# The opening of a gated stream encoder with its first weights in 128-column transfers, and the opening work put in another order

**Profile.** How to read it: one execution, slowest core, us unless ns; L and a number is a source line. 1 busy time by engine, 2 the same in 40 slices (tenths; PEclk the granted TensorE clock), 3 DMA queues, 4 the chain that set the end, 5 groups by cost and what they waited for, 6 DMA issues and landing times.

```text
span 806.3 us, 12766 instructions; the slowest of 8 cores (804.6 to 806.3 us)
## 1 busy us (share of the span) xinstructions
PE 789.7 (98%) x3965; PEld 385.7 (48%) x4034; DVE 490.7 (61%) x794; ACT 275.7 (34%) x463; POOL 130.1 (16%) x302
## 2 busy tenths in 40 slices
PE   8999999999999999999999999999999999999996
PEld 4666448444444444444444444444444444444442
DVE  3678447658555855477555855477555855477435
ACT  4452325243423333342424333342424333342222
POOL 4765002130103000210103000210103000210001
PEclk9999999999999999999999999999999999999999
DMA  8999773750151503241151403241141403253002
GB/s 208 166 170 168 163 181 49 229 194 2 27 131 52 157 2 74 84 154 55 28 131 53 156 2 69 89 157 54 27 131 53 157 1 72 86 136 126 2 6 105
DMA packets 50059, 78.72 MB, mean 98 GB/s; under 512 B 31917, under 2 KB 32045, under 8 KB 49738
## 3 DMA queue, kind: packets, MB, share of 16 engines
q1 hardware_dynamic: 44838, 61.51, 25.9%
q0 software_dynamic: 5152, 16.39, 12.0%
q10 hardware_dynamic: 4, 0.01, 0.0%
HBM read 66.93 MB, written 18.50 MB: 106 GB/s over the span
## 4 chain that ended last, share of the span: by engine, by line
PE 93%; DMA 2%; issue 1%; DVE 1%; ACT 0%; POOL 0%; POOLq 0%; DVEq 0%; SPq 0%; ACTq 0%
PE ps L404 56%; PE ps L479 14%; PE ps L471 7%; PE ps L463 7%; PE ps L601 6%; DMA Win<-w_in 2%; PE ps L437 1%; DMA xr<-xp 1%; PE ps L394 0%; DVE ZB L844 0%; DVE s_bf L851 0%; PE ps L448 0%; PE ps L499 0%; POOL stats L1092 0%; DVE GB L833 0%
## 5 line engine op out<-in xcount | busy, mean ns | idle before, releaser
L404 PE MATMUL ps<-hT,Win 128*128 128x512 bf16 (+1 forms) x2252 | 481.9, 367 | 3.8 <-DMA Win<-w_in 1.0
L404 PEld LDWEIGHTS ps<-hT,Win 128*128 128x128 bf16 x2304 | 223.9, 98 | 240.0 <-issue 2.1
L914 DVE TENSOR_TENSOR SL<-ps,SL 128x512 f32<-128x512 f32 (+1 forms) x72 | 47.7, 662 | 143.3 <-PE ps L463 143.1
L1089 POOL TENSOR_SCALAR stats<-stats 128x1 f32<-128x1 f32 (+1 forms) x103 | 25.0, 243 | 606.8 <-ACT junk L632 287.4
L479 PE MATMUL ps<-Wo,mg 128*128 128x512 bf16 x496 | 109.8, 379 | 0.8
L697 ACT ACTIVATE SL<-ps 128x512 f32<-128x512 f32 (+1 forms) x72 | 41.3, 573 | 144.1 <-PE ps L404 134.5
L479 PEld LDWEIGHTS ps<-Wo,mg 128*128 128x128 bf16 x512 | 50.1, 98 | 60.2
L934 DVE TENSOR_TENSOR xr<-ps,xr 128x512 f32<-128x512 f32 x68 | 46.2, 689 | 45.2 <-PE ps L479 45.2
L471 PE MATMUL ps<-s_bf,Wb 128*128 128x512 bf16 x255 | 65.6, 379 | 0.3 <-DVE s_bf L851 0.2
L463 PE MATMUL ps<-fa,Wa 128*128 128x512 bf16 x256 | 65.7, 379 | 0.0
L700 ACT ACTIVATE SU<-ps 128x512 f32<-128x512 f32 (+1 forms) x72 | 41.3, 573 | 62.8 <-PE ps L404 62.7
(11 more groups left out here) (118 smaller groups left out, 543.1 us busy)
## 6 DMA issues: line engine op xcount, KB each, us to landing
xr<-xp SPq DMA_DIRECT2D x64, 512.0 KB, 8.5
yp<-xr SPq DMA_DIRECT2D x32, 512.0 KB, 2.7
Win<-w_in POOLq DMA_DIRECT2D x16, 512.0 KB, 13.3
Wo<-w_o POOLq DMA_DIRECT2D x2, 1024.0 KB, 12.2
Wa<-w_a POOLq DMA_DIRECT2D x4, 256.0 KB, 32.2
Wb<-w_b POOLq DMA_DIRECT2D x4, 256.0 KB, 33.6
xr<-xs SPq DMA_DIRECT2D x2, 512.0 KB, 7.1
ys<-xr SPq DMA_DIRECT2D x2, 512.0 KB, 3.2
```

Source lines behind the costliest of these rows:

```text
L404: ins = pe.matmul(out=b[:, 0:t.cols], lhsT=win_w(kc, c0), rhs=t.hT[:, kc, :], start=(kc == 0), stop=(kc == 7))
L914: dve.tensor_tensor(out=sa, in0=bank_of["ya", ti, j][:, 0:n], in1=sa, op=ALU.mult).then_inc(*ma_sb.inc((ti, j)))
```

**Timings so far.**

| what | before |
|---|---|
| time, median of 3 runs | 807.86 us (807.71 to 808.63) |
| time of the profiled execution | 807.79 us |
| its span on the slowest core | 806.3 us |
| TensorE busy | 789.7 us, 98% of the span |
| VectorE, ScalarE, GpSimd busy | 61%, 34%, 16% |
| TensorE's share of the chain that ended last | 93% |
| DMA share of that chain | 2% for `Win<-w_in`, 1% for `xr<-xp` |
| DMA engines busy from 10 to 90 us | 0.92 to 1.06 of full in every 10 us |

**Reference program.**

```python
def _layer(x, prev_pool, pos0, sgu_chunk, norm_g, w_in, w_pool, pool_scale, ln_g, ln_b, w_s, b_s, w_a, w_b, w_o):
    h = _rmsnorm(x, norm_g)
    proj = h @ w_in                    # 1024 -> 4608
    a, g_a, u, v, g_b, r_a, r_b = jnp.split(proj, idx, axis=-1)
    pa = _pool_mix(a, prev_pool, pos0).reshape(B, L, N_POOL_GROUPS, POOL_GROUP)
    pa = jnp.einsum('blgc,gcd->blgd', pa, w_pool).reshape(B, L, D_POOL) * pool_scale
    y_a = (jax.nn.silu(g_a) * pa) @ w_a
    v_hat = _layernorm(v, ln_g, ln_b)
    y_b = (jax.nn.silu(g_b) * _spatial_gate(u, v_hat, w_s, b_s, sgu_chunk)) @ w_b
    merged = jax.nn.sigmoid(r_a) * y_a + jax.nn.sigmoid(r_b) * y_b
    return x + merged @ w_o, a, v_hat
```

**Modification.**

`w_in` lies in blocks of 128 columns in SBUF, and the columns of v and the first two groups of g_b and u come in as halves (128 columns each) instead of blocks of 256. The bytes before the first u are asked for in the same order, save that `consts` now stands behind u's halves instead of before u. `consts` gets three columns of padding. TensorE multiplies v of the first two tiles in parts of 128 columns: the first part of sub-tiles 0 and 1 stands ahead of the transposes of sub-tile 2, and parts 1 and 2 ahead of those of sub-tile 3. One fill is left out. The small products `bs`, `tails` and fold(0) stand earlier on TensorE, VectorE and ScalarE, `wsum` a little later, and two products gu(., 2) earlier on VectorE. The later tiles compute the same with new index expressions.

```diff
-        Win = sb("Win", [P, 18, 8, 256], BF16)
+        Win = sb("Win", [P, 36, 8, P], BF16)
...
-            def v_half(ti, s, h):
+            def v_part(ti, s, q):
                 t, b = tiles[ti], bank_of["v", ti, s]
-                landed(win_in[C_V // 256 + h])
+                if ti == 0:
+                    pe.wait_ge(*hT_sb[0, s])
+                landed(win_in[C_V // P + q])
                 for kc in range(8):
-                    ins = pe.matmul(out=b[:, h * 256:(h + 1) * 256], lhsT=t.hT[:, kc, s * P:(s + 1) * P],
-                                    rhs=Win[:, C_V // 256 + h, kc, :], start=(kc == 0), stop=(kc == 7))
-                return ins
+                    ins = pe.matmul(out=b[:, q * P:(q + 1) * P], lhsT=t.hT[:, kc, s * P:(s + 1) * P],
+                                    rhs=Win[:, C_V // P + q, kc, :], start=(kc == 0), stop=(kc == 7))
+                if q == 3:
+                    ins.then_inc(*v_ps.inc((ti, s)))
...
-            transposes((0, 0), 2)
-            transposes((0, 1), 2)
-            transposes((0, 2), 2)
-            for s in range(2):
+            transposes((0, 0), 1)
+            transposes((0, 1), 3)
+            for s in range(4):
                 bank("v", 0, s, at=s)
-                pe.wait_ge(*hT_sb[0, s])
-                v_half(0, s, 0)
+            v_part(0, 0, 0)
+            v_part(0, 1, 0)
+            transposes((0, 2), 1)
+            for q in (1, 2):
+                v_part(0, 0, q)
+                v_part(0, 1, q)
             transposes((0, 3))
-            bank("v", 0, 2, at=2)
-            pe.wait_ge(*hT_sb[0, 2])
-            v_half(0, 2, 0)
-            v_half(0, 0, 1).then_inc(*v_ps.inc((0, 0)))
-            bank("v", 0, 3, at=3)
-            pe.wait_ge(*hT_sb[0, 3])
-            v_half(0, 3, 0)
-            for s in range(1, 4):
-                v_half(0, s, 1).then_inc(*v_ps.inc((0, s)))
+            for q in range(3):
+                v_part(0, 2, q)
+            for s in range(3):
+                v_part(0, s, 3)
+            for q in range(4):
+                v_part(0, 3, q)
             transposes((1, 0))
...
-            load_win(C_V)
+            load_half(C_V)
+            load_half(C_V + P)
             prep((0, 0))
-            load_win(C_V + 256)
+            load_half(C_V + 2 * P)
             prep((0, 1))
+            load_half(C_V + 3 * P)
             load(xbuf(("p", 1, 0))[:, :], xs_d[0:P, :], xs_in[0])
+            prep((0, 2))
             load(xs1, xs_d[P:2 * P, :], xs_in[1])
-            prep((0, 2))
-            load_win(C_GB)
+            load_half(C_GB)
+            prep((0, 3))
+            load_half(C_GB + P)
+            load_half(C_U)
+            load_half(C_U + P)
+            pool.wait_ge(*grow_sb[1])
             load(cons, cons_d[:, :], cons_in)
-            prep((0, 3))
-            load_win(C_U)
-            pool.wait_ge(*grow_sb[1])
+            prep((1, 0))
             load(pc, pc_d[:, :], pc_in)
             load_wit(0)
             load(xhalo, xh_d[:, :], halo_in)
-            prep((1, 0))
+            prep((1, 1))
             load_win(C_GA)
-            prep((1, 1))
             v_stats(0, 0)
             v_stats(0, 1)
+            load_wit(1)
             v_stats(0, 2)
             v_stats(0, 3)
-            load_wit(1)
             load_wit(3)
```

More of the change, by code:

```diff
@@ L64, in build_program @@
     pc_d = din("pool_consts", [P, 768])
-    cons_d = din("consts", [P, 781])
+    cons_d = din("consts", [P, 784])
     ng_d = din("norm_g", [1, D])
@@ L155, in build_program @@
                 t.SL, t.SU, t.GA, t.GB = SL, SU, GA, GB
+        HALVES = [c // P + i for c, n in ((C_V, 4), (C_GB, 2), (C_U, 2)) for i in range(n)]
         xs1 = Wof[:, 0:1024]
@@ L166, in build_program @@
         v4 = lambda ap: ap.rearrange("p (g i) -> p g i", g=4)
-        cons = mgf[:, 0:781]
+        cons = mgf[:, 0:784]
         WT32 = mgf[:, 0:512]
@@ L172, in build_program @@
         WiT = [buf[:, lo:lo + 512].bitcast(BF16) for buf, lo in ((mgf, 1024), (mgf, 1536), (fg_row, 0), (fg_row, 512))]
-        Wst = hTf[(NTT - 2) % 2][:, :].rearrange("p (i k n) -> p i k n", i=2, k=8)
+        Wst = hTf[(NTT - 2) % 2][:, :].rearrange("p (i k n) -> p i k n", i=4, k=8)
         lng_col = lambda g: cols[:, g:g + 1]
@@ L224, in build_program @@
         tr_in = [[sig("tr_in%d%d" % (b, s), [t for t in later if t % 2 == b], 16) for s in range(4)] for b in range(2)]
-        win_in = [sig("win_in%d" % i, [0], 16) for i in range(18)]
+        win_in = [sig("win_in%d" % i, [0], 16) if i % 2 == 0 or i in HALVES else None for i in range(36)]
         wa_in = [sig("wa_in%d" % i, [0], 16) for i in range(4)]
@@ L242, in build_program @@
         spp_out = sig("spp_out", [0], 16)
-        set_ps = sig("set_ps", ["g0", "g1", "bs", "wsum", "tails"])
+        set_ps = sig("set_ps", ["g0", "g1", "bs", "tails", "wsum"])
         tr_ps = sig("tr_ps", PREP[:7])
@@ L336, in win_w @@
         def win_w(kc, c0):
-            return Win[:, c0 // 256, kc, c0 % 256:c0 % 256 + P]
+            return Win[:, c0 // P, kc, :]
         def quarter(W, kc, j):
@@ L401, in w_in_group @@
                 if c0 >= C_GA:
-                    landed(win_in[c0 // 256])
+                    landed(win_in[c0 // P] or win_in[c0 // P - 1])
                 for kc in range(8):
@@ L513, in tensor_program @@
                           stop=True).then_inc(*set_ps.inc("g%d" % h))
+            b = bank("bs", at=4)
+            pe.wait_ge(*bs_in[0])
+            pe.matmul(out=b[:, :], lhsT=ones[0:1, :], rhs=row0, start=True, stop=True).then_inc(*set_ps.inc("bs"))
             pe.wait_ge(*set_dve["s_ones"])
             pe.wait_ge(*set_pool["identb"])
-            transposes((0, 0), 2)
-            transposes((0, 1), 2)
-            transposes((0, 2), 2)
-            for s in range(2):
+            transposes((0, 0), 1)
+            transposes((0, 1), 3)
+            for s in range(4):
                 bank("v", 0, s, at=s)
-                pe.wait_ge(*hT_sb[0, s])
-                v_half(0, s, 0)
-            transposes((0, 3))
-            bank("v", 0, 2, at=2)
-            pe.wait_ge(*hT_sb[0, 2])
-            v_half(0, 2, 0)
-            v_half(0, 0, 1).then_inc(*v_ps.inc((0, 0)))
-            bank("v", 0, 3, at=3)
-            pe.wait_ge(*hT_sb[0, 3])
-            v_half(0, 3, 0)
-            for s in range(1, 4):
-                v_half(0, s, 1).then_inc(*v_ps.inc((0, s)))
+            v_part(0, 0, 0)
[4 more added lines that the diff above has]
+                v_part(0, 1, q)
+            transposes((0, 3))
+            for q in range(3):
[4 more added lines that the diff above has]
+                v_part(0, 3, q)
             transposes((1, 0))
@@ L542, in tensor_program @@
                 pe.wait_ge(*hT_sb[1, s])
[L543 to L547, removed]
+                for q in range(4):
+                    v_part(1, s, q)
+            fold(0)
+            b = bank("tails")
+            for g in range(4):
+                ins = pe.matmul(out=b[:, g * 64:(g + 1) * 64], lhsT=Wp[:, g, :], rhs=cpt[:, g, :], start=True, stop=True)
+            ins.then_inc(*set_ps.inc("tails"))
             b = bank("wsum")
@@ L551, in tensor_program @@
             gb(1, 0)
+            turn[0] = 2
             gb(1, 1)
@@ L554, in tensor_program @@
             u(1, 1)
-            fold(0)
             transposes("h")
[L557 to L560, removed]
             z(0, 0)
             z(0, 1)
+            a_ga(0, 0)
             z(1, 0)
             z(1, 1)
-            a_ga(0, 0)
             fold(1)
@@ L601, in tensor_program @@
                         ins = pe.matmul(out=b[:, :], lhsT=tiles[ti].hT[:, kc, s * P:(s + 1) * P],
-                                        rhs=Win[:, C_V // 256:C_V // 256 + 2, kc, :], start=(kc == 0), stop=(kc == 7))
+                                        rhs=Win[:, C_V // P:C_V // P + 4, kc, :], start=(kc == 0), stop=(kc == 7))
                     ins.then_inc(*v_ps.inc((ti, s)))
@@ L713, in fold @@
                     act.wait_ge(*fold_ps[g, i])
-                    act.activation(out=Win[:, g // 2, 4 * i:4 * i + 4, (g % 2) * P:(g % 2) * P + P],
+                    act.activation(out=Win[:, g, 4 * i:4 * i + 4, :],
                                    in_=v4(bank_of["fold", g, i][:, :]), func=AF.Copy).then_inc(*fold_sb.inc((g, i)))
@@ L739, in scalar_program @@
             gb(0, 0)
+            square("h")
             v_apply(0, 3)
             gb(0, 1)
-            square("h")
             act.wait_ge(*psq[1, 1])
[L744 to L748, removed]
             fold(0)
-            evict("h")
             act.wait_ge(*set_ps["tails"])
@@ L753, in scalar_program @@
                            func=AF.Copy).then_inc(*set_act.inc("tails"))
+            v_apply(1, 0)
+            act.wait_ge(*xn_sb[0, 1])
+            gb(1, 0)
+            v_apply(1, 1)
+            gb(1, 1)
+            evict("h")
             act.wait_ge(*xn_sb[0, 2])
@@ L962, in vector_program @@
```

(29 more changed lines are left out.)

**Effect.** About level: a run takes 0.22% more time than it did.

| what | before | after |
|---|---|---|
| median time, run beside each other | 808.96 us | 809.95 us |
| ratio after to before, 95% interval | | 1.0022 (1.0012 to 1.0031) |
| mean span of the eight cores, profiled executions | 805.30 us | 806.55 us |
| slowest core's span, profiled executions | 806.3 us | 808.0 us |
| start of the first halo product, mean of the cores | 43.68 us | 44.73 us |

The change made the kernel slower, by about 0.2%, 1.8 us by the ratio.

The account below looks back on a forecast made before the run. The prediction took TensorE, busy for 98% of the span, to bound the kernel. It summed 807.9 - 1.0 (u's wait) + 0.4 (start of v) to 807.2 us, range 805.3 to 809.0.

Parts of the forecast that it names:

- TensorE bounds the kernel: Whole span: TensorE is busy 98% of it, so a microsecond won or lost before the first u product passes to the end.
- The wait for u goes: Before u: TensorE's 1.02 us idle for weights vanishes with `consts` (2.2 us) moved behind: -1.0 us, up to 2.
- The start of v: Opening: v's first part runs at about 13 us, but TensorE idles some 2.5 before sub-tile 2; with narrower matmuls, +0.4 us.
- The 0.3 us for narrower matmuls: In the start of v: narrower matmuls cost some 0.3 us, an estimate, counted within the +0.4.
- The earlier fold: The fold, moved earlier, needs weights that the queue delivers in time, by the same order; no separate size given.
- The way to the other side: Before sub-tile 2: idle keeps 0.21 us per 256 columns some 3.5 us longer, delaying v; about 809.6 us; slower: 0.18.

**Why the prediction was wrong.**

The forecast was a gain of 0.7 us, to 807.2: a wait of 1.0 us for u's weights goes, a new start of v costs 0.4. The kernel became slower by a ratio of 1.0022, about 1.8 us.

**The main cause.** The new opening transfers delay what stands behind them: the 128-column halves bring the same bytes later, and GpSimd's new order of requests holds up a root (GpSimd's step between the square of a sub-tile's rows and their scaling). With the transfers of the change alone put into the kernel before, and every compute order left as it was, the kernel measured 809.53 us, a ratio of 1.0022, and 1.52 us more on the mean core. On GpSimd's queue the 16.39 MB went in 5728 packets where they had gone in 5152. The first half of v landed 1.4 us sooner, and what stands behind it later: the second sample rows at 22.33 us (20.95 before) and the halo, the 16 rows ahead of a core's half prompt, at 34.11 (31.93). ScalarE works in order and stood still for them: 1.23 to 2.40 us for the halo on four of eight cores, on none before. That the halves, and not the later asking, delay the landing is shown twice. With v alone in blocks again the halo landed at 32.62 us, and at 33.88 with halves on the same chip, though asked for 1.5 us sooner. With the requests in their old order, asked at 18.44 us behind halves, it landed at 35.22; in the kernel before with the new order of requests, asked at 23.43 behind blocks, at 32.84. The requests are the smaller part: that last kernel lost 0.53 us on the mean core. The Trainium skill, "DMA: Bandwidth & Descriptors", section "Rules for kernel authors", says to coalesce many small transfers into one large transfer, and of those under 64 KB that one pays mostly overhead. The halves here are of 256 KB, well above that size, and even so the halo behind them landed 2.2 us later.

**The second cause, hidden behind the first.** TensorE's new order of v makes sub-tile 3's transposes wait for the third of v's four halves, and in the change itself this order sets the sample tile's transposes. With v in blocks again, so that rows and halo landed in time, the kernel still took 810.37 us (1.0028). With the order put back and the halves kept it took 809.65 us (1.0022). Either delay is enough by itself. That the transfers alone and the whole change both give 1.0022 is in part chance: with the transfers alone the mean core loses 1.52 us and the slowest stands 1.06 us above it; in the change the mean core is at 806.46 us, about 1.1 over the 805.3 to 805.4 of the kernel before on two other chips, and the slowest 1.97 above it.

**"TensorE bounds the kernel, so a microsecond won or lost in the opening passes to the end."** This step failed for what is won. Up to the first halo product, at about 43 us, the pace is set by transfers, GpSimd's roots and ScalarE. With `b_s` alone moved ahead, TensorE came up to a microsecond early to a fold, waited 0.66 to 1.01 us there for ScalarE, and the time was the same (1.0003, 0.9994 to 1.0013). Busy for 98% of the span is a mean over 806 us; in this stretch TensorE's work had slack, and before, too, every core's TensorE stood 0.20 us at the halo product for ScalarE.

**"The wait for u goes: -1.0 us, since `consts` no longer stands ahead of u."** The wait went: 0.65 us in the mean of the eight cores before, none after. It bought nothing that a run shows, and the sum of the queue was wrong. The 2.2 us of `consts` were taken out of u's way, but u's first half landed at 28.57, only 0.45 us ahead of the block before (29.02), and the second at 29.90, behind it: the halves ahead had used up most of what `consts` gave back. The prediction held the queue's rate fixed at 176 GB/s whatever the size of the pieces. This is the term that was missing, for u and for all that stands behind the halves.

**"The start of v: about +0.4, since the idle ahead of sub-tile 2 and the early half nearly cancel."** The idle came, 0.48 to 1.01 us for sub-tile 1's eviction on seven cores where 2.5 was feared, but more of it elsewhere: two cores waited 2.0 and 2.7 us for the first half, and the other six 1.27 to 1.74 us for the third, which the change put ahead of sub-tile 3's transposes. The sample tile's transposes came at 25.06 in the mean, before 23.75: +1.31, not +0.4. Putting the order of v back alone won 0.31 us of that and no time, for then ScalarE waited up to 3.37 us for the sample rows. The 0.3 us for narrower matmuls no run shows by itself; after, 80 of 128 columns took 4.63 us where 48 of 256 had taken 5.40, which over the 192 of both tiles is some 0.3, an estimate.

**"The earlier fold needs weights that the queue delivers in time, by the same order."** It passed over the gain of the change and its condition. On the four cores that did not wait for the halo, the stretch from the sample tile's transposes to the halo product took 18.89 us, 1.04 less than the mean before; with the late order alone put back the kernel took 812.01 us (1.0052). But the halo's square now stands ahead of the rest of v on ScalarE, so the halo's lateness became a wait of 1.2 to 2.4 us, which the prediction put at nothing.

**The way to the other side, "the idle keeps the slow matmul rate for 3.5 us more, 809.6 us".** That its size is near the measured one is luck; the cause that it names is a small part. The slow rate did last on two of the eight profiled cores. But matmuls of no use put into TensorE's waits took every low clock away (a mean granted clock under 0.996 on 0 of 64 cores, counted over the executions, against 14 of 56 in the change), and the kernel stayed at 1.0023, its slowest core at 807.92 us against 808.43.

**What stays open.** The halves alone, with requests, orders and `consts` as before, were not run, nor was `consts` moved alone. Of the 1.52 us that the transfers cost on the mean core, the halves' share follows only by taking off the 0.53 us of the requests, measured on another chip: about 1.0. Nor were blocks and the old order of v put back together, with the late order kept, which these readings would favour.

**What to carry to other kernels.**

On a full queue, cutting a transfer in halves brought the first half sooner in the mean and everything behind it later; count the landing of what stands behind, not only of what is cut. A request costs time on the engine that makes it, too: here each took some 0.55 us of GpSimd's program, and three of them ahead of a root delayed that root. An engine that works in order turns one late load into a wait for all that stands behind its first use, so the use of the last load in a queue may belong last, too (not tried here). Where two delays run side by side, undoing either shows nothing: look for the kernel in which one is alone, and read the milestones core by core, where the undisturbed cores show what the rest of the change is worth.

**What the hardware showed that was not expected.**

The cost of more packets on a full queue was large. On each of three chips four halves of v in place of two blocks, among other differences, moved the second sample rows: by 1.23 us (22.10 against 20.87), 1.23 (22.29 against 21.06) and 1.36 (22.88 against 21.52). In the second pair nothing else in GpSimd's queue differed. The whole queue's 576 packets more, 36 on each of 16 engines, took some 2.7 us of the span of each: about 75 ns for a packet, an estimate from shares that scatter by some 0.2% of the span, 1.6 us, around their mean from core to core. That it is the number of packets that costs, and nothing else about the halves, is argued from these figures and not shown.

TensorE's granted clock fell after idle times that the change made. Core 7 of the change waited 2.68 us for the first half, and the clock read 0.50 behind it; the windows view of that core (stretch, length, busy time of PE, PEld, DVE, ACT, POOL with counts, then granted clock, DMA share, GB/s):

```profile
14.00:16.00 2.00, 0.59 (x11) 0.62 (x12) 0.36 (x1) 1.31 (x3) 1.28 (x3) 0.98 1.10 201
16.00:18.00 2.00, 2.00 (x20) 1.72 (x18) 0.92 (x1) 0.00 (x0) 1.65 (x4) 0.50 1.09 230
18.00:20.00 2.00, 2.00 (x27) 2.00 (x26) 0.00 (x0) 1.02 (x1) 0.00 (x0) 0.66 1.00 315
```

0.50 is the lower of its two levels, 1.2 GHz, and it read 0.66 in the next stretch. In the kernel with the late order alone put back, core 1 waited 0.51 and 1.02 us in the fold and then read 0.50 from 48 to 50 us. Core 3 of the change waited 2.02 us and ran its matmuls as slowly (8 of 128 columns in 1.01 us at 15.01 and at 17.02, later 80 in 4.63), while its clock read 1.00 in every stretch of 2 us: here, near the start of the span, the matmul's own time told more than the record of the clock.
